# Two attentions in one unrolled program with three-pass projections, and two overflow blocks inside the expert loop

## What was changed

- The normalised input is kept as two arrays, a rounded one (`h_hi`) and the rest (`h_lo`), made in `normalise_input`. `merge` uses them and no longer makes its own.
- `fox` and `nsa` become one straight program, `mixers`, with no loops: 8 pairs, 200 units. Each projection is three passes of rounded operands (hi·hi, hi·lo, lo·hi) over 16 matmul tiles instead of one float32 matmul each, and its weights are split by ScalarE and VectorE. Values are projected like keys and then transposed. The next pair's projections are issued by TensorE two units before the pair's first unit, ahead of the transposes and value products of the last two units of the pair before.
- The compressed branch is one unit of 512 columns per head (8 units in place of 64). The tiles go 0, 1, ..., 7. There are four `X` buffers instead of three.
- The outputs of the two mixers go through DRAM, and `merge` loads them and does the gate products first. The sum over `cmp_w1` in `gates_and_forget` is 32 matmuls instead of VectorE work.
- The pipelined expert loop has 34 rounds: two more, for the first two overflow blocks. The overflow loop is there for what is left.

```diff
-                        act.activation(hT[:, 4 * b:4 * b + 4, bass.ds(i * P, P)],
-                                       tps[s][b][:, :].rearrange("p (k t) -> p k t", t=P), ACT.Copy).then_inc(copied, 1)
+                        act.activation(h_hi[:, 4 * b:4 * b + 4, bass.ds(i * P, P)],
+                                       tps[s][b][:, :].rearrange("p (k t) -> p k t", t=P), ACT.Copy).then_inc(hi_done, 1)
...
+            def split(i, s):
+                for b in range(2):
+                    dve.wait_ge(hi_done, i * 2 + (b + 1))
+                    dve.tensor_tensor(h_lo[:, 4 * b:4 * b + 4, bass.ds(i * P, P)],
+                                      tps[s][b][:, :].rearrange("p (k t) -> p k t", t=P),
+                                      h_hi[:, 4 * b:4 * b + 4, bass.ds(i * P, P)].bitcast(F32), ALU.subtract
+                                      ).then_inc(copied, 1)
...
+                    if s > 0:
+                        split(i - 1, (s - 1) % 2)
+                    if s == 3:
+                        split(i, s % 2)
...
-                    last = pe.matmul(tl[half][:, :], w[:, k, :], hT[:, k, half * 512:(half + 1) * 512],
-                                     start=(k == 0), stop=(k == ND - 1))
+                    pe.matmul(tl[half][:, :], w_hi[:, k, :], h_hi[:, k, cols], start=(k == 0), stop=False)
+                    pe.matmul(tl[half][:, :], w_hi[:, k, :], h_lo[:, k, cols], start=False, stop=False)
+                    last = pe.matmul(tl[half][:, :], w_lo[:, k, :], h_hi[:, k, cols], start=False, stop=(k == ND - 1))
...
-            pe.wait_ge(cmp_step, 3 + LEVELS)
-            pe.matmul(pec_ps[:, :], added[:, 0, :], g.ones[:, 0:1], start=True, stop=True).then_inc(cmp_step, 1)
+            pe.wait_ge(cmp_step, 2)
+            pe.wait_ge(w1_loaded, 32)
+            pe.wait_ge(w1_cleared, 2)
+            for l in range(CMP_LEN):
+                last = pe.matmul(pec_ps[:, :], w1[:, l, :], pe_cols[:, l:l + 1], start=(l == 0), stop=(l == CMP_LEN - 1))
+            last.then_inc(cmp_step, 1)
...
+        self.items = []
+        for pair in range(8):
+            kinds = "vkq" if pair < 4 else "ckvq" if pair % 2 == 0 else "q"
+            self.items += [Item(pair, kind) for kind in kinds]
...
+        self.units = []
+        for pair in range(8):
+            for h in range(2):
+                if pair < 4:
+                    self.units += [Unit(pair, h, i, FOX) for i in range(NT)]
+                else:
+                    self.units.append(Unit(pair, h, 0, CMP))
+                    self.units += [Unit(pair, h, i, br) for i in range(NT) for br in (SEL, WIN)]
...
+    def project(item):
+        hi, lo, out = a.w.hi[item.slot], a.w.lo[item.slot], a.S[item.s % 2]
+        a.wait_for_s(pe, item.s)
+        pe.wait_ge(a.w_lo_done, item.j + 1)
+        for half in range(2):
+            cols = slice(half * 512, (half + 1) * 512)
+            for k in range(ND):
+                pe.matmul(out[:, cols], hi[:, k, :], h_hi[:, k, cols], start=(k == 0), stop=False)
+                pe.matmul(out[:, cols], hi[:, k, :], h_lo[:, k, cols], start=False, stop=False)
+                last = pe.matmul(out[:, cols], lo[:, k, :], h_hi[:, k, cols], start=False, stop=(k == ND - 1))
+        last.then_inc(a.projected, 1)
...
+    def hook(pair):
+        items = {item.kind: item for item in plan.items_of(pair)}
+        if pair < 4:
+            project(items["v"])
+            project(items["k"])
+            turn_values(pair, items["v"])
+            project(items["q"])
+        elif pair % 2 == 0:
+            grp = (pair - 4) // 2
+            project(items["c"])
+            project(items["k"])
+            project(items["v"])
+            wait(pe, a.combined, plan.first[pair] - 3)
+            compress(grp)
+            turn_values(pair, items["v"])
+            project(items["q"])
+            compress_out(grp)
+        else:
+            project(items["q"])
...
+        if u.br == CMP:
+            for i in range(NT):
+                slot = i // 4 * 4 + i % 2 * 2 + i // 2 % 2
+                cols, tile = slice(slot * HD, (slot + 1) * HD), slice(i * P, (i + 1) * P)
+                pe.matmul(out[:, cols], a.q[u.h][:, tile], a.kc_hi[:, :], start=True, stop=False)
+                last = pe.matmul(out[:, cols], a.q[u.h][LOW, tile], a.kc_lo[:, :], start=False, stop=True)
+            last.then_inc(a.scored, 1)
+            return
...
+        if u.br == CMP:
+            for half, rows in enumerate((LOW, HIGH)):
+                for b in range(NT // 2):
+                    i = b // 2 * 4 + half * 2 + b % 2
+                    last = pe.matmul(out[:, i * HD:(i + 1) * HD], a.PT[n % 2][rows, b * P:(b + 1) * P], a.vc[rows, :],
+                                     start=True, stop=True)
...
-    for n in range(N):
-        if n + 2 < N:
+    for n in range(plan.N):
+        if plan.opens(n + 2):
+            hook(plan.units[n + 2].pair)
+            turn(n)
+            weigh(n - 1)
             scores(n + 2)
...
+    def split(item):
+        act.wait_ge(a.w.loaded[item.slot], item.loads)
+        wait(act, a.projected, item.j - 1)
+        act.activation(a.w.hi[item.slot][:, :, :], a.w.raw[item.slot][:, :, :], ACT.Copy).then_inc(a.w_hi_done, 1)
...
+        if u.br == CMP:
+            act.activation(x, x, ACT.Exp, scale=-1.0).then_inc(a.probs, 1)
+            return
...
+            load_merge_weights(sp, d, None, w_o[0], 0, loaded[0])
+            for y, source in ((yaT, ya_dram), (ybT, yb_dram)):
+                sp.dma_start(y[:, :, :], source.rearrange("(k p) n -> p k n", p=P)).then_inc(y_loaded, 16)
...
-                        pe.matmul(out, w_hi[m][:, k, :], h_hi[:, k, :], start=(k == 0), stop=False)
-                        pe.matmul(out, w_hi[m][:, k, :], h_lo[:, k, :], start=False, stop=False)
-                        end = pe.matmul(out, w_lo[m][:, k, :], h_hi[:, k, :], start=False, stop=(k == ND - 1))
+                        pe.matmul(out, w_hi[m][:, k, :], h_hi[:, k, halves[h]], start=(k == 0), stop=False)
+                        pe.matmul(out, w_hi[m][:, k, :], h_lo[:, k, halves[h]], start=False, stop=False)
+                        end = pe.matmul(out, w_lo[m][:, k, :], h_hi[:, k, halves[h]], start=False, stop=(k == ND - 1))
                 end.then_inc(multiplied, 1)
+                pe.wait_ge(y_loaded, 32)
+                for m, y in enumerate((yaT, ybT)):
+                    for k in range(NY):
+                        end = pe.matmul(bank[s][2 + m][:, :], w_o[s][m][:, k, :], y[:, k, halves[h]],
+                                        start=(k == 0), stop=(k == NY - 1))
+                end.then_inc(merged, 1)
...
-            def split_h(h):
-                act.wait_ge(multiplied, h * ND + 2)
-                with act.Fori(0, ND) as k:
-                    act.activation(h_hi[:, bass.ds(k, 1), :], hT[:, bass.ds(k, 1), halves[h]], ACT.Copy
-                                   ).then_inc(h_hi_done, 1)
...
-    LAST_DOWN = 3 * N_EXP - 1
+    N_LOOP = N_EXP + 2
+    LAST_DOWN = 3 * N_LOOP - 1
...
-            with eng.Fori(0, (N_OVF + 1) // 4) as q:
-                with eng.If(used > q * 4):
-                    with eng.Fori(0, 2) as half:
-                        j = q * 2 + half
-                        for s in range(2):
-                            with eng.If(used > j * 2 + s):
-                                body(j * 2 + (N_EXP + s), s, j + N_EXP // 2)
+            with eng.Fori(0, (N_OVF - 1) // 2) as j:
+                with eng.If(used > j * 2 + 2):
+                    for s in range(2):
+                        with eng.If(used > j * 2 + (2 + s)):
+                            body(j * 2 + (N_LOOP + s), s, j + N_LOOP // 2)
...
+            first, second = (sp.value_load(overflow[0:1, 1 + j:2 + j], min_val=0, max_val=N_EXP - 1) for j in range(2))
+            sp.wait_ge(lo_done, (N_EXP - 2) * 6)
+            w.load_gate(sp, d, first, 0)
             up(N_EXP - 2)
             down(N_EXP - 2)
+            sp.wait_ge(lo_done, (N_EXP - 1) * 6)
+            w.load_gate(sp, d, second, 1)
+            sp.wait_ge(lo_done, (N_EXP - 1) * 6 + 2)
+            w.load_up(sp, d, first)
             down(N_EXP - 1)
+            sp.wait_ge(lo_done, N_EXP * 6 + 2)
+            w.load_up(sp, d, second)
+            sp.wait_ge(lo_done, N_EXP * 6 + 4)
+            w.load_down(sp, d, first)
+            sp.wait_ge(lo_done, (N_EXP + 1) * 6 + 4)
+            w.load_down(sp, d, second)
```

More of the change, by code:

```diff
@@ L407, in _ @@
         def _(dve):
[L410 to L417, removed]
+            dve.wait_ge(w_split, 1)
+            dve.tensor_tensor(w_lo[:, :, :], w[:, :, :], w_hi[:, :, :].bitcast(F32), ALU.subtract).then_inc(w_split, 1)
             dve.wait_ge(loaded, 48)
@@ L466, in load_nsa_q @@
[L466 to L487, removed]
-class Unit:
-    def __init__(self, h, i, k0, nk, br, first):
-        self.h, self.i, self.k0, self.nk, self.br, self.first = h, i, k0, nk, br, first
```

(197 more changed lines are left out.)

1038 lines of the change are left out of this document (519 added, 519 removed).

## What the kernel has to compute

```python
h = rmsnorm(x, g_pre_mix[l]) * (1 + sc_m) + sh_m
proj = h @ w_in[l]
q_a, kv_a, gl_a, qkv_b, f_b, mg = jnp.split(proj, IN_SPLITS, axis=-1)
...
y_a = nsa_attention(q_a, kcmp, vcmp, kslc, vslc, kwin, vwin, g_a, ...)
#   per 128-token query block and head: pc (compressed keys), ps (selected), pw (window of 512)
#   out = gb[..., 0:1] * oc + gb[..., 1:2] * osel + gb[..., 2:3] * ow
y_b = forgetting_attention(q_b, k_b, v_b, f_b + b_forget[l])
mixed = (g_merge_a * (y_a @ w_o_nsa[l]) + g_merge_b * (y_b @ w_o_fox[l])) @ w_out[l]
x = x + gt_m * rmsnorm(mixed, g_post_mix[l])
h2 = rmsnorm(x, g_pre_ffn[l]) * (1 + sc_f) + sh_f
y = hierarchical_moe(h2, ...)   # 32 experts, top 2; tokens in blocks of 128 per expert:
#   (jax.nn.silu(xe @ w_gate[e]) * (xe @ w_up[e])) @ w_down[e]
x = x + gt_f * rmsnorm(y, g_post_ffn[l])
```

## Baseline

| | before |
|---|---|
| median of 3 runs | 2223.74 us |
| the profiled execution's own time | 2215.74 us |
| its span | 2214.0 us |
| TensorE matmul busy | 1918.5 us (87%) |
| VectorE busy | 1210.7 us (55%) |
| ScalarE busy | 1000.1 us (45%) |
| loads of `wup`, one per expert block | 34 |
| mean granted TensorE clock | 0.944 |

### Profiler output for the unedited kernel

How to read it: one execution, slowest core, us unless ns; L and a number is a source line. 1 busy time by engine, 2 the same in 40 slices (tenths; PEclk the granted TensorE clock), 3 DMA queues, 4 the chain that set the end, 5 groups by cost and what they waited for, 6 DMA issues and landing times. The chain is left out here.

```text
span 2214.0 us, 31188 instructions
## 1 busy us (share of the span) xinstructions
PE 1918.5 (87%) x9394; PEld 1442.0 (65%) x9394; DVE 1210.7 (55%) x2116; ACT 1000.1 (45%) x1441; POOL 322.6 (15%) x629
## 2 busy tenths in 40 slices
PE   1599999999988989999999999749999999999760
PEld 0367866867877677876666644437877777777540
DVE  4723422414444144556555432268888888888535
ACT  2223423424554255542221113227777777777534
POOL 0200000101111011210000001111222222222004
PEclk9999999998899999999999999859999999999875
DMA  8110110510000000135545351148999999999716
GB/s 278 29 48 20 47 28 19 190 29 11 2 10 2 1 11 2 29 76 154 151 133 151 94 214 57 47 171 326 399 399 399 399 399 399 399 399 378 284 70 237
DMA packets 236330, 358.98 MB, mean 162 GB/s; under 512 B 27201, under 2 KB 125513, under 8 KB 236113
## 3 DMA queue, kind: packets, MB, share of 16 engines
q1 hardware_dynamic: 222802, 308.18, 40.3%
q0 software_dynamic: 7200, 26.22, 3.1%
q10 hardware_dynamic: 6240, 23.60, 2.7%
HBM read 323.33 MB, written 34.64 MB: 162 GB/s over the span
## 5 line engine op out<-in xcount | busy, mean ns | idle before, releaser
L2072 DVE TENSOR_TENSOR w_lo<-room,w_hi 128x2048 fp32r<-128x2048 f32 x102 | 232.9, 2285 | 48.2 <-ACT w_hi L1970 48.2
L1970 ACT ACTIVATE w_hi<-room 128x2048 fp32r<-128x2048 f32 x102 | 194.9, 1913 | 24.3 <-DMA room<-in_w_exp_down_dram 19.7
L2072 DVE TENSOR_TENSOR w_lo<-wup,w_hi 128x2048 fp32r<-128x2048 f32 x68 | 155.5, 2292 | 55.6 <-ACT w_hi L1970 55.6
L1970 ACT ACTIVATE w_hi<-wup 128x2048 fp32r<-128x2048 f32 x68 | 129.9, 1916 | 98.2 <-DMA wup<-in_w_exp_up_dram 75.9
L1886 PE MATMUL GP<-w_hi,xT_hi 128*128 128x512 f32 x272 | 113.2, 416 | 33.2 <-DVE xT_lo L2065 33.2
L669 ACT ACTIVATE nsa_X<-nsa_X,nsa_low 128x64 f32<-128x64 f32 (+4 forms) x192 | 115.7, 602 | 52.9 <-DVE nsa_low L696 52.6
L620 PE MATMUL nsa_O<-nsa_v,nsa_PT 128*128 128x64 f32 x1056 | 135.9, 274 | 0.0
L696 DVE CUSTOM_DVE_ANT_0 nsa_X<-nsa_S,room 128x64 f32<-128x64 f32 (+4 forms) x192 | 104.5, 545 | 56.9 <-PE nsa_S L597 34.7
L620 PEld LDWEIGHTS nsa_O<-nsa_v,nsa_PT 128*128 128x128 f32 x1056 | 133.4, 198 | 2.2 <-issue 0.8
L1917 PE MATMUL YP<-w_hi,aT_hi 128*128 128x512 f32 x272 | 112.1, 412 | 17.1 <-DVE aT_lo L2083 17.1
L662 ACT ACTIVATE nsa_PT<-nsa_T 128x512 f32<-128x512 f32 (+4 forms) x200 | 82.0, 424 | 85.2 <-PE nsa_T L608 84.8
(11 more groups left out here) (352 smaller groups left out, 4217.1 us busy)
## 6 DMA issues: line engine op xcount, KB each, us to landing
wup<-in_w_exp_up_dram SPq DMA_DIRECT2D x34, 2048.0 KB, 10.6
room<-in_w_exp_down_dram SPq DMA_DIRECT2D x34, 2048.0 KB, 11.2
wgate<-in_w_exp_gate_dram SPq DMA_DIRECT2D x17, 2048.0 KB, 11.6
room<-in_w_exp_gate_dram SPq DMA_DIRECT2D x17, 2048.0 KB, 11.6
expert_rows<-mod_ffn ACTq DMA_DIRECT2D x34, 512.0 KB, 6.2
mg_wada<-in_w_ada_dram SPq DMA_DIRECT2D x32, 512.0 KB, 3.8
mix_wq<-in_w_in_dram SPq DMA_DIRECT2D x16, 512.0 KB, 3.9
expert_rows<-room SPq DMA_DIRECT2D x16, 512.0 KB, 7.8
```

Source lines behind the costliest of these rows:

```text
L1970: act.activation(w_hi[n][:, part], raw[:, part], ACT.Copy).then_inc(hi_done, 1)
L2072: dve.tensor_tensor(w_lo[n][:, part], raw[:, part], w_hi[n][:, part].bitcast(F32), ALU.subtract).then_inc(lo_done, 1)
```

## Forecast, written ahead of the run

The prediction took TensorE to bound the mixers and DMA (share 1.01) the expert loop. It summed 60 + 45 - 10 + 57 - 17 = 135 us less, 2223.7 to 2088 us, range 2045 to 2125 us.

## On the chip

Change in run time: +13.7%.

The changed kernel takes 2527.56 us (median of 4 runs, 2517.13 to 2529.72) against 2222.9 us: a ratio of 1.1365, with a 95% interval of 1.1317 to 1.1414. It is 305 us slower, where 135 us less had been forecast.

A forecast was written before the change was run, and what follows sets the result against it.

The forecast's parts named there:

- the projections: Mixers: 22 projections as three passes, about 10.7 us each against 13.8 us, less value transposes of about 8 us: 60 us saved.
- the idle time: NSA: 46 us idle and slow-clock time, largely at pair starts; projecting among last units and 8 compressed units return about 45 us.
- the experts: Expert stage: two overflow blocks move from a 103 us stretch into the loop, costing 36 us plus about 10 us drain: 57 us saved.
- way to a slower time: Mixers: 200 unrolled units bound by the engine chain, each 1.0 us longer: 200 us lost, about 2290 us; chance of slower 0.02.
- the rising order: Mixers: tiles in rising order put short units together, bound by their chain of engines: 10 us given back.
- The added work ahead of the first projection: Input normalisation: VectorE, 9.5 of 10 us busy, gets 16 more passes of 512 columns: about 10 us added.
- The outputs' trip through DRAM and the later start of merge: Step from mixers into merge: the outputs' trip through DRAM and merge's later start add about 7 us.

## Review

### Why the time rose and not fell

**The main cause.** The pass of the scores with the keys' rest was cut from 128 contracted rows to 64. With that, each pair of score passes took longer at either clock, and TensorE ran most of the attention at its lower clock level, 1.2 instead of 2.4 GHz (823 of the mixers' 1188 us, where it had been 70 of 870). The mixers' mean granted clock went from 0.96 to 0.65 and their time from 870 to 1188 us, 318 us more, in a kernel that is 305 us slower. With 128 rows put back in that pass, and all the rest of the change kept, the kernel took 2134.7 us, 85 us less than the kernel before in those runs. The old kernel with 64 rows in that pass and no other edit took 2699.1 us in place of 2219.4 us. So the cut is enough for the loss, and without it there is no loss.

**What it acts on.** There are two effects, and by the estimate below the second is the larger.

- The passes start further apart. Where 128-row and 64-row matmuls take turns, a matmul's weight load starts only with the matmul; where all have 128 rows, it runs up to 0.23 us ahead. A pair of passes of 512 columns takes 0.84 us in place of 0.55 us at the full clock, and 1.43 us in place of 1.00 us at the lower level. The durations do not show it (745 and 731 ns for the two passes), as their modelled ends cover the wait. As an estimate, the differences for each width, taken over all 352 pairs of the mixers at the clock that each of them had, come to 130 us, and with the clock up throughout they would come to some 100 us.
- The clock stays down. With 128 rows it came back within 3 to 24 us of attending each time that it fell. With 64 rows it came back in FoX in some cases, and in NSA it stayed at 0.50 for four stretches of 157 to 160 us. The mixers took 407 us more with 64 rows than with 128 (1188 against 781 us), so by the estimate above some 280 us of this are the clock's.

Filling the other 64 rows with zeros gave 2142.5 us and removed both effects, so it is the rows in use and not the data. Whether the clock answers to the rows themselves or to the waits between the matmuls is open: every run has both or neither. A kernel with all passes of 64 rows was not run.

The Trainium skill, in "TensorE: Matmul & The Clock Gate" (Part 1), describes a monitor that sets the clock by how busy the array has been. The profile's busy time would then have the full clock granted in a stretch with 124.94 of 125 us busy, and the measured clock was 0.50. The measurement decides against that reading of busy time, but not against the page's rule, for this busy time counts the waits just described. The same page (Part 4) says that transposes do not count as busy time in the same way. The attention has 848 of them. No run here varies them, so their share in this is open.

**The prediction, point by point.**

- It summed savings for the projections, the idle time and the experts, and had no term for the score matmuls, whose pass with the keys' rest was cut to 64 rows. That the attention would run as before was taken for granted, and this is the step that failed: the cut cost 0.3 to 0.4 us for each pair of 512-column passes and kept the clock down, 393 us in all by the run that undid it alone. The prediction named the clock (0.94 in NSA, 0.87 in a stretch of 48 units) only as a loss to be won back. Its forecast of 2088 us therefore missed by 440 us.
- Its way to a slower time was that each unit would take 1.0 us longer by the chain of engines, 2290 us. The slower time came, but by another mechanism: TensorE was busy for 1152 of the mixers' 1188 us and was not waiting for other engines. With the old tile order put back alone the kernel still took 2489.6 us.
- Apart from that, the mixers were to take 95 us less (60 for three-pass projections, 45 for idle time and clock, 10 given back by the rising order). With the 128-row pass they took 780.5 us, 89 us less than the 869.6 us before. A projection measured 10.9 us where 10.7 us had been worked out from merge. That the sum came near is in part luck: TensorE still idled 41 us there against 58 us before, and the clock averaged 0.92 against 0.96, so the clock's share of the 45 us was not won back. The 10 us did not show either: with 128 rows and the old order together the ratio was 0.9692 (0.9624 to 0.9761), against 0.963 (0.960 to 0.966) with the rising order.
- Two overflow blocks in the expert loop were to save 57 us and saved 34 us. The time of a block was mis-sized, and the stretch compared with was too long, as the views that follow show.
- The added work ahead of the first projection was put at 10 us and took 20 us. The outputs' trip through DRAM and the later start of merge were put at 7 us; the last part of this section has what they took.

The expert stage of the kernel before (first and last start of the groups, after the durations in ns):

```profile
L1886 PE MATMUL GP<-w_hi,xT_hi x272: 387/389/794, 1481.2 to 2137.0; 128*128 128x512 f32 x136
...
L1918 PE MATMUL YP<-w_lo,aT_hi x272: 387/389/628, 1513.2 to 2157.0; 128*128 128x512 f32 x136
```

and of the kernel after:

```profile
L2042 PE MATMUL GP<-w_hi,xT_hi x272: 387/389/794, 1826.9 to 2441.1; 128*128 128x512 f32 x136
...
L2073 PE MATMUL YP<-w_hi,aT_hi x272: 389/389/795, 1858.5 to 2469.0; 128*128 128x512 f32 x136
```

The first gate product of the last block, in the timeline of the kernel after:

```profile
2436.35 0.39 PE L2042 MATMUL GP<-w_hi,xT_hi 128*128 128x512 f32 x1
```

In the loop the first gate products of the 34 blocks start over 609.4 us (1826.9 to 2436.35), 33 steps of 18.5 us, and from the last of them to that block's last product 33 us more pass. The prediction had 18.1 us per block, from dividing a stretch of 580 us that ends before the 32nd block's last product, and 18.1 + 10 us for the last block with its drain. The steps make 12 us of the miss and the last block 5 us. The other 7 us are in what it compared with: it took 683 us for the stage before, where 675.8 us pass from the first gate product to the last product. In the kernel before, too, the blocks start 18.4 us apart.

What stands ahead of the first projection, in the kernel after: the passes that make the rest of the normalised input, which were forecast at about 10 us, and then the timeline of the gates stage:

```profile
L293 DVE TENSOR_TENSOR h_lo<-tps,h_hi 128x512 f32 x16 | 10.3, 685 | 4.4 <-ACT h_hi L250 4.4
```

```profile
112.69 1.87 PE L408 MATMUL fps<-ident,f_ln 128*8 128x128 f32 x8 [4.20 <-DVE f_ln L453]
...
114.35 13.65 PE L414 MATMUL pec_ps<-pe_cols,cmp_w 128*128 128x1 f32 x64
...
117.21 0.30 SPq L373 DMA_DIRECT2D fsum<-f_turned  x1
...
132.19 0.29 PEld L723 LDWEIGHTS at_S<-h_hi,mix_hi 128*128 128x128 f32 x1 [4.28 <-DVE mix_lo L992]
```

The 16 passes are the 10.3 us that were forecast, and the stage begins 9 us later (its first products at 94.6 us, before at 85.5 us). What was missed is the sum over `cmp_w1`: VectorE had done it beside TensorE's own work, and now the 32 matmuls of the new sum, 64 in the trace at 0.21 us each, run alone for 13.65 us at the end of the stage. The store of the forget sums, which ended the stage before, is issued 11 us ahead of their end.

At the other end, the step into merge (timeline of the kernel after):

```profile
1308.75 0.34 SPq L1223 DMA_DIRECT2D mixed_a<-at_yT  x1
...
1315.43 1.06 ACT L1407 ACTIVATE mix_hi<-mix_raw 128x1024 fp32r<-128x1024 f32 x1 [7.22 <-DMA w_o<-in_w_o_fox_dram]
...
1317.46 2.36 DVE L1430 TENSOR_TENSOR mix_lo<-mix_raw,mix_hi 128x1024 fp32r<-128x1024 f32 x2 [8.78 <-ACT mix_hi L1408]
...
1319.97 0.76 PE L1388 MATMUL mg_ps<-h_hi,mix_hi 128*128 128x512 f32 x1 [12.02 <-DVE mix_lo L1430]
```

The last outputs are stored at 1308.75 us, the weights are split only after that, and the first gate product starts at 1319.97 us, after 12 us in which TensorE idles. In the kernel before it idled 3.3 us between its last transposes and the first gate product, so the change costs about 9 us here. The prediction had 7 us for this, and it is within the mixers' figures above.

### What to carry to other kernels

When some matmuls of a stream are cut to fewer rows, their recorded durations hardly change, but the starts may spread, and the granted clock may stay down for everything on TensorE. Look at the starts and at the clock of the stretch before and after, not at the busy share, which reads as good or better when the engine is slow (87% before, 90% after). If fewer rows are all the computation needs, pad with zeros and keep the rows: here that was worth 385 us.

### What was not expected of the hardware

- TensorE can be counted busy for 124.94 of 125 us and be granted 0.50 of its clock throughout. Its stream differs from one that is granted mostly 1.00 only in the rows of a small part (288 of 3056 records of score, transpose and value matmuls, and the like of them in the compressed units), and in the waits that come with them.
- In the kernel after, the weight load of a 64-row matmul between 128-row ones starts with the matmul and not ahead of it, as does the load of the 128-row one that follows. For passes of 512 columns that is 0.3 us per pair at the full clock.
- Zeros in the added rows did as well as numbers: 2142.5 us against 2134.7 us, with intervals of the ratio of 0.956 to 0.973 and 0.960 to 0.966.
- It works in both directions. At a FoX pair start of the old kernel the profile shows TensorE idle for 2.2 of 8 us and the clock stays at 1.00; with the 64-row pass it shows 1.4 of 8 us idle and the clock falls. And it came back late or not at all while attending, where with 128 rows it came back within 24 us.
